# A two-layer hybrid decoder step on one core: the ring of weight slabs with three places in place of four

## The chip, the cores and the metric

The kernel runs on one core of one Trainium2 chip. The metric is device time in microseconds (us) of one execution. Three runs of the kernel before took 2093.45 to 2094.96 us, with a median of 2094.76 us.

## What is computed

Two decoder layers are applied to 256 prompt tokens and to 32 sample tokens (8 sequences of 4), 288 token columns in all, with D_MODEL = 1024 and everything in float32. Each layer normalises, projects with one wide matrix into three token mixers (HGRN2 recurrence, Mamba-2 SSD, dilated attention with a key and value cache for the sample tokens), projects each branch back, adds the branches under sigmoid gates, and applies one output projection. The first layer then has a dense SwiGLU stage, the second a SwiGLU over 8 experts of which each token uses 2.

```python
proj = h @ w_in                       # (L, N_IN), N_IN = 7944 columns
...
mixed = (gates[:, :, 0] * (y_hg @ w_out_hg)
         + gates[:, :, 1] * (y_ssm @ w_out_ssm)
         + gates[:, :, 2] * (y_att @ w_out_att))
out = mixed.astype(h.dtype) @ w_o
...
def swiglu(h, w_up, w_down):
    g, u = jnp.split(h @ w_up, 2, axis=-1)
    return (jax.nn.silu(g) * u) @ w_down
```

Weights are read once each. The slabs of this case carry w_in, the three w_out matrices and w_o of both layers and the dense w_ffn_up and w_ffn_down of the first. The experts' weights go through a ring of their own.

## The kernel before

**Memory.** One SBUF tensor `mem` (L110) holds, one behind the other in each partition, a scratch area `arena` (18816 floats), a second one `over` (16384 floats) and the ring of weight slabs (L113, L114): RING places of SLAB = 2048 floats, 8 KB per partition, 1 MB in all. When the mixers and the dense stage are over, the experts' own ring `eslot` (L119) takes the memory from float 11136 on: MRING = 7 places of 4608 floats, which end exactly where four slab places end. It is bound by progress semaphores, not by RING.

**The slabs.** `plan_slabs` (from L602) lists 122 slabs in the order in which TensorE (PE) uses them. A mixer has 35 of w_in (numbers 0 to 34 in the first layer, 78 to 112 in the second), then two of w_out_hgrn, two of w_out_ssm, one of w_out_att and four of w_o (35 to 43, and 113 to 121). The dense stage has 22 of w_ffn_up and 12 of w_ffn_down (44 to 77). Slab n lies in place n % RING. With each slab goes `last_use`: the PSUM bank whose filling ends the last product on it.

**Loading.** All slab loads are issued by SyncE (SP), in one list of instructions with all other loads and stores of the mixers, and run as one DMA queue. The helper is

```python
def weights_until(n_end):
    for n in range(issued[0], n_end):
        if n >= RING:
            last = last_use[n - RING]
            sp.wait_ge(*(fast_used(last) if last in range(N_FAST) else filled(last)))
        for c0, src in slabs[n]:
            ...
            sp.dma_start(...).then_inc(slab_in[n % RING], 16)      # L722
    issued[0] = max(issued[0], n_end)
```

SP's list is written out by hand. At each point it calls `weights_until(first_slab[L] + RING)` (L754), `weights_until(first_slab[L] + t // 2 + RING)` for a projection step t (L767), and around the attention `weights_until(out0 + RING)` (L820), `+ RING + 1` (L826) and `+ RING + 4` (L835), where out0 is the layer's first w_out slab. Between these stand waits and transfers of other kinds: the states of the recurrences, the cache of keys and values (`load_cache`, L742 to L745), the stores of new keys and values (`store`, L727), and in the first layer three copies of 1 MB and one of 384 KB from DRAM to DRAM (L847, L848) that seed the experts' token buffers. Only the two calls at the end, `weights_until(len(slabs) - 1)` and, after the load of the router's weights (L851), `weights_until(len(slabs))`, have no RING in them. The experts' slabs follow (L871); the first four wait for counts that PE gives when the attention's products and the first w_o tile are done, the next three for all eight w_o tiles.

**Use.** PE takes the slabs in order (`take_slab`, and L1692 for the w_out slabs): it waits for `slab_in`, does the slab's products, and goes on. All PE products go through one helper, L1080, and transposes through L1086. In the attention stage PE works through a hand-written order of score products, transposes of cached keys and `out_tile` products. The first w_out_ssm slab is first used by `out_tile(1, 0)`, in the first of four rounds, though the second w_out_hgrn slab, which is one place ahead of it in the ring, is not used before the third round; the second w_out_ssm slab is used after the fourth.

**VectorE (DVE).** Six w_in slabs of each layer and all dense slabs but two are multiplied by a fast scheme (seven products of half-size blocks for eight), for which DVE first adds blocks of the slab (`mixer_weight_sums`, L2581; `weight_sums`, L3060). DVE therefore waits for a slab too (L2584, L3063), in the dense stage one slab ahead of PE.

Of the kernel before, what the change touches and what calls it, by code (L numbers as in the profile page):

```python
# [12 lines left out]
P = 128  # L13
# [25 lines left out]
PADT = PADW + DB * (TAIL + DS)  # L39
CW = PADT - TAIL  # L40
SLAB = 2048
RING = 4
ESLAB = 4608
MRING = 7
CAP = 96
# [49 lines left out]
def hybrid_decoder(nc, x_prompt, x_sample, state_hgrn, state_ssm, state_conv, cache_kv_w128, cache_kv_w512,  # L95
# [6 lines left out]
    with ctx:  # L102
        def sb(name, shape, dt=F32):
            return ctx.enter_context(nc.sbuf_tensor(name, shape, dt))

        def sem(name):
            return ctx.enter_context(nc.semaphore(name))


        mem = sb("mem", [P, 18816 + 16384 + RING * SLAB])  # L110
        arena = mem[:, 0:18816]
        over = mem[:, 18816:18816 + 16384]
        ring = mem[:, 18816 + 16384:18816 + 16384 + RING * SLAB]  # L113
        slot = [ring[:, i * SLAB:(i + 1) * SLAB] for i in range(RING)]  # L114
        xT = sb("xT", [P, KT, T])
# [206 lines left out]
        bank_drained = [sem(f"bank_drained{i}") for i in range(8)]  # L322
        slab_in = [sem(f"slab_in{i}") for i in range(RING)]
        st_out = sem("st_out")
# [266 lines left out]
        last_use = []  # L591
        slab_dmas, in_slot = [], [0] * RING

# [3 lines left out]
        def add_slab(last, *parts):  # L597
            in_slot[len(slabs) % RING] += len(parts)
            slab_dmas.append(in_slot[len(slabs) % RING])
            slabs.append(parts)  # L600
            last_use.append(last)
# [2861 lines left out]
```

How the kernel before makes its waits and increments, by code:

```python
        def load_rounds(eng, end):  # L641
            eng.wait_ge(rounds_ready, 1)
            eng.reg_load(end, rounds)
# [66 lines left out]
        @block.sync  # L710
# [3 lines left out]
            def weights_until(n_end):  # L714
                for n in range(issued[0], n_end):
                    if n >= RING:
                        last = last_use[n - RING]
                        sp.wait_ge(*(fast_used(last) if last in range(N_FAST) else filled(last)))
                    for c0, src in slabs[n]:
                        k, w = src.shape[1], src.shape[2]
                        sp.dma_start(slot[n % RING][:, c0:c0 + k * w].rearrange("p (k n) -> p k n", k=k),
                                     src).then_inc(slab_in[n % RING], 16)
                issued[0] = max(issued[0], n_end)
# [21 lines left out]
            for b, (t0, n) in enumerate(BLK):
                src = x_prompt[0, t0:t0 + n, :] if t0 < TP else x_sample.rearrange("b i d -> (b i) d")
                sp.dma_start(arena[0:n, b * D:(b + 1) * D], src).then_inc(x_in, 16)
            for L in range(DEPTH):
                ag = first_slab[L] + NS_HG + NS_SSM
                weights_until(first_slab[L] + RING)
                if L > 0:
                    sp.wait_ge(*filled(("dt", L - 1)))
                    sp.wait_ge(stored, 16 * stores[0])
                    sp.wait_ge(*filled(("ssm_s", L - 1, 3, 3)))
                    sp.wait_ge(*drained(("oT", L - 1)))
# [8 lines left out]
                weights_at(AT_KD)
                sp.wait_ge(*filled(("kdtok", L, 2)))
                load_s0(L, 0)
```

## Time and profile before

| what | us |
|---|---|
| median of three runs | 2094.76 |
| the profiled execution's own time | 2095.35 |
| its span, first to last instruction | 2093.6 |
| PE busy | 2061.1 |
| DVE busy | 784.8 |
| ScalarE (ACT) busy | 404.9 |
| GpSimd (POOL) busy | 157.2 |
| DMA, mean over the span | 262 GB/s |

The profile is one execution. The 1.75 us between its span and its own time lie outside the instructions. Times within a view are counted from the first instruction. The stages follow each other: mixer of the first layer to about 487 us, dense stage to about 717 us, mixer of the second layer to about 1200 us, experts to the end. A DMA has two times: when SP issued it, and how long it took from there to landing, which is when its semaphore is full.

### The profile page before, as it was taken

Reading aid. Unit: us, or ns where it says so; the run is one execution under the profiler, and the core shown is the slowest. Engines: PE = TensorE matmul, PEld = TensorE weight load, DVE = VectorE, ACT = ScalarE, POOL = GpSimd, SP = SyncE. Lnnn points to the kernel's source line nnn. Section 1 sums busy time; section 2 is a strip of 40 time slices with the busy share of each in tenths; the row PEclk is TensorE's granted clock in tenths of the full one; section 3 lists DMA queues with packets and bytes.
Section 4 is the critical chain, followed back from the end, with each engine's and each line's share of the span. In section 5 each row is a group of like instructions: output and inputs, shape, how many; then the busy total and the mean of one; then the engine's idle time right before and its main releaser. Section 6 shows DMA issues by size and latency. Waiting matters only on the chain.

```text
span 2093.6 us, 45799 instructions
## 1 busy us (share of the span) xinstructions
PE 2061.1 (98%) x20277; PEld 1372.8 (66%) x20277; DVE 784.8 (37%) x1493; ACT 404.9 (19%) x772; POOL 157.2 (8%) x222
## 2 busy tenths in 40 slices
PE   7999999999999999999999999999999999999998
PEld 5977777778999997777777735353544444444435
DVE  5896333535676578643254310100101010101013
ACT  3423424311221143333342210000000000000000
POOL 3501020000000031112100010000000000000001
PEclk9999999999999999999999999999999999999999
DMA  5434535695554543453477699999999999999996
GB/s 167 142 110 142 172 115 161 191 269 158 147 157 147 159 141 122 128 161 116 151 198 221 257 381 412 409 411 409 412 408 412 407 411 408 403 411 395 413 411 239
DMA packets 287993, 548.81 MB, mean 262 GB/s; under 512 B 12883, under 2 KB 218501, under 8 KB 271348
## 3 DMA queue, kind: packets, MB, share of 16 engines
q1 hardware_dynamic: 279808, 535.85, 70.9%
q10 hardware_dynamic: 6644, 5.58, 0.9%
q0 software_dynamic: 1344, 4.45, 0.6%
q8 instruction: 160, 2.62, 0.5%
q14 instruction: 37, 0.30, 0.0%
HBM read 527.15 MB, written 22.50 MB: 263 GB/s over the span
## 4 chain that ended last, share of the span: by engine, by line
PE 93%; DMA 3%; DVE 2%; POOL 1%; issue 1%; ACT 1%; POOLq 0%; DVEq 0%; ACTq 0%
PE bank L1080 90%; PE bank L1086 3%; DMA mem<-in_w_moe_up_dram 1%; DMA mem<-in_w_moe_down_dram 1%; ACT mem L2057 1%; DVE mem L2543 0%; DVE mem L2880 0%; DVE mem L2547 0%; DVE hflat L2576 0%; POOL quarterm L937 0%; DVE mem L2906 0%; POOL lmask L913 0%; POOL lmask L915 0%; DVE col L2913 0%; DVE hflat L2543 0%
## 5 line engine op out<-in xcount | busy, mean ns | idle before, releaser
L1080 PE MATMUL bank<-mem 128*32 128x256 f32 (+9 forms) x13288 | 1097.9, 387 | 11.9 <-DVE mem L2880 3.5
L1080 PEld LDWEIGHTS bank<-mem 128*32 128x32 f32 (+3 forms) x13288 | 713.6, 128 | 377.6 <-issue 219.6
L1080 PE MATMUL bank<-hflat,mem 128*128 128x288 f32 (+3 forms) x2688 | 572.9, 371 | 0.9 <-ACT hflat L2057 0.7
L1080 PEld LDWEIGHTS bank<-hflat,mem 128*128 128x128 f32 (+2 forms) x2688 | 443.2, 188 | 102.9 <-issue 12.2
L2057 ACT ACTIVATE mem<-bank 128x288 f32<-128x288 f32 (+10 forms) x423 | 180.1, 430 | 818.0 <-PE bank L1080 753.5
L1080 PE MATMUL bank<-mem,steps 128*32 128x384 f32 (+1 forms) x3072 | 289.8, 539 | 0.0
L2543 DVE TENSOR_TENSOR mem<-mem 128x512 f32<-128x512 f32 (+10 forms) x328 | 231.2, 733 | 29.3 <-PE bank L1080 19.1
L1080 PEld LDWEIGHTS bank<-mem,steps 128*32 128x32 f32 x3072 | 102.5, 110 | 184.0 <-issue 181.9
L2547 DVE SCALAR_TENSOR_TENSOR hflat<-hflat,bank 128x512 f32<-128x512 f32 x24 | 15.1, 683 | 411.6 <-ACT hflat L2057 411.6
L2057 ACT ACTIVATE hflat<-bank 128x512 f32<-128x512 f32 (+1 forms) x40 | 19.6, 554 | 571.1 <-PE bank L1080 548.7
L2057 ACT ACTIVATE mem<-mem 128x1152 f32<-128x1152 f32 (+9 forms) x125 | 92.1, 738 | 99.2 <-DVE mem L2635 63.9
L2547 DVE SCALAR_TENSOR_TENSOR mem<-mem,bank 128x288 f32<-128x288 f32 (+1 forms) x73 | 34.1, 486 | 138.5 <-ACT mem L2057 100.2
L1086 PE MATMUL bank<-ident,mem 128*128 128x128 f32 (+3 forms) x503 | 70.5, 279 | 12.7 <-DMA mem<-in_x_sample_dram 6.7
L1086 PEld LDWEIGHTS bank<-ident,mem 128*128 128x128 f32 (+3 forms) x503 | 57.7, 143 | 27.1 <-issue 10.4
L1036 POOL DMA_INDIRECT mem<-yslots,mem x6 | 5.8, 974 | 836.1 <-PE bank L1080 834.6
L2550 DVE SCALAR_TENSOR_TENSOR mem<-mem,bank 128x384 f32<-128x384 f32 (+2 forms) x45 | 18.4, 438 | 107.9 <-PE bank L1080 107.2
L2057 ACT ACT_TABLE_LOAD x41 | 52.6, 1283 | 17.4 <-issue 10.9
L2543 DVE TENSOR_TENSOR mem<-mem,bank 128x256 f32<-128x256 f32 (+2 forms) x92 | 37.5, 408 | 34.7 <-PE bank L1080 32.5
L2550 DVE SCALAR_TENSOR_TENSOR hflat<-hflat,bank 128x512 f32<-128x512 f32 x24 | 15.1, 683 | 77.2 <-PE bank L1080 77.2
L2547 DVE SCALAR_TENSOR_TENSOR mem<-mem 128x288 f32<-128x288 f32 (+3 forms) x45 | 27.5, 611 | 7.5 <-ACT mem L2057 6.0
L1028 POOL TENSOR_TENSOR mem<-mem 128x288 f32<-128x288 f32 x16 | 12.7, 793 | 207.3 <-DVE mem L2547 207.0
L2714 DVE SCALAR_TENSOR_TENSOR mem<-mem,vecs 128x312 f32<-128x312 f32 x48 | 26.2, 545 | 1.7
(250 smaller groups left out, 747.2 us busy)
## 6 DMA issues: line engine op xcount, KB each, us to landing
mem<-in_w_moe_up_dram SPq DMA_DIRECT2D x64, 2048.0 KB, 22.6
mem<-in_w_moe_down_dram SPq DMA_DIRECT2D x56, 2048.0 KB, 23.1
mem<-in_w_moe_up_dram SPq DMA_DIRECT2D x32, 2304.0 KB, 24.7
mem<-in_w_in_dram SPq DMA_DIRECT2D x70, 1024.0 KB, 5.4
mem<-in_w_moe_up_dram SPq DMA_DIRECT2D x16, 1536.0 KB
mem<-in_w_ffn_up_dram SPq DMA_DIRECT2D x44, 512.0 KB, 5.1
mem<-in_cache_kv_w_dram SPq DMA_DIRECT2D x26, 512.0 KB, 4.7
mem<-in_cache_kv_w_dram SPq DMA_DIRECT2D x74, 128.0 KB, 4.6
```

Source lines behind the costliest of these rows:

```text
L1028: say(gp.tensor_tensor(gates[:, m, :], gates[:, m, :], gates[:, 8 + m, :], ALU.add), "two_summed", L, m + 1)
L1036: return gp.indirect_dma_start(dst, None, src, bass.IndirectOffsetOnAxis(ap=slots, axis=0), bounds_check=last_row, oob_is_err=False)
L1080: return mm(out, lhsT, rhs, start=start, stop=stop, skip_group_check=True)
L1086: return nc.tensor.transpose(out, in_, ident[0:k, 0:k])
L2057: return nc.scalar.activation(out, in_, f, **kw)
L2543: return ve.tensor_tensor(out, a, b, op)
L2547: return ve.scalar_tensor_tensor(out, tanh, 1.0, b, ALU.add, ALU.mult)
L2550: return ve.scalar_tensor_tensor(out, a, 0.5, b, ALU.mult, op)
L2714: ins = ve.scalar_tensor_tensor(cv[:, m, 0:CW], xpad[:, m, j:j + CW], w[j], cv[:, m, 0:CW], ALU.mult, ALU.add)
```

## The change

RING becomes 3, and the size of `mem` is written with the number 4, so that it stays as it is and the experts' ring still fits; the last 2048 floats are used by the experts alone. Every expression with RING follows: places n % 3, the wait for `last_use[n - 3]`, three semaphores, and calls of `weights_until` that reach one slab less far, but for the two without RING.

```diff
@@ -39,7 +39,7 @@
 PADT = PADW + DB * (TAIL + DS)
 CW = PADT - TAIL
 SLAB = 2048
-RING = 4
+RING = 3
 ESLAB = 4608
 MRING = 7
 CAP = 96
@@ -107,7 +107,7 @@
             return ctx.enter_context(nc.semaphore(name))
 
 
-        mem = sb("mem", [P, 18816 + 16384 + RING * SLAB])
+        mem = sb("mem", [P, 18816 + 16384 + 4 * SLAB])
         arena = mem[:, 0:18816]
         over = mem[:, 18816:18816 + 16384]
         ring = mem[:, 18816 + 16384:18816 + 16384 + RING * SLAB]
```

## Rows read from the trace of the kernel before

**Rows 1.** The page: span, and busy time of each engine.

```profile
span 2093.6 us, 45799 instructions
...
PE 2061.1 (98%) x20277; PEld 1372.8 (66%) x20277; DVE 784.8 (37%) x1493; ACT 404.9 (19%) x772; POOL 157.2 (8%) x222
```

**Rows 2.** Busy time by stretch: engines, PE clock, DMA share, GB/s; within the experts.

```profile
1300.00:1350.00 50.00, 50.00 (x620) 20.77 (x616) 2.86 (x4) 2.45 (x5) 0.00 (x0) 1.00 1.02 410
```

**Rows 3.** Waits of PE: who waited for whom, total, times, longest.

```profile
PE bank L1086 <- DMA mem<-in_x_sample_dram: 6.7, 1, 6.7
```

**Rows 4.** Line L722, 76 to 100 us: three w_in slabs, nothing else loading.

```profile
DMA to landing us min/median/max: 5.0/5.1/5.2
```

**Rows 5.** Timeline of SP around the first layer's w_out_ssm slabs: start, duration, instruction.

```profile
359.82 0.58 SPq L722 DMA_DIRECT2D mem<-in_w_out_ssm_dram  x1
...
362.94 0.79 SPq L722 DMA_DIRECT2D mem<-in_w_out_ssm_dram  x1
```

**Rows 6.** The w_out_ssm slab issued at 362.94 us.

```profile
DMA to landing us min/median/max: 11.2/11.2/11.2
```

**Rows 7.** Timeline of PE, 369 to 375 us; idle time before it in brackets.

```profile
371.74 2.18 PE L1080 MATMUL bank<-mem 128*128 128x288 f32 x8
...
374.62 0.60 PE L1080 MATMUL bank<-mem 64*128 64x128 f32 x6 [0.27 <-DVE mem L2547]
```

**Rows 8.** Timeline of SP, second layer: the second w_out_ssm slab.

```profile
1058.77 0.59 SPq L722 DMA_DIRECT2D mem<-in_w_out_ssm_dram  x1
```

**Rows 9.** That slab, issued at 1058.77 us.

```profile
DMA to landing us min/median/max: 10.7/10.7/10.7
```

**Rows 10.** Timeline of PE, second layer: first use of the first w_out_ssm slab.

```profile
1067.29 2.18 PE L1080 MATMUL bank<-mem 128*128 128x288 f32 x8
```

**Rows 11.** Timeline of SP, first layer, 434 to 480 us.

```profile
434.44 14.31 SPq L722 DMA_DIRECT2D mem<-in_w_o_dram  x3
...
455.31 1.83 SPq L847 DMA_DIRECT2D xslots<-in_x_prompt_dram  x3
...
457.82 0.58 SPq L722 DMA_DIRECT2D mem<-in_w_o_dram  x1
```

**Rows 12.** The w_o slab issued at 457.82 us.

```profile
DMA to landing us min/median/max: 14.6/14.6/14.6
```

**Rows 13.** Timeline of SP: the load released by the end of the second w_o slab.

```profile
471.66 2.43 SPq L722 DMA_DIRECT2D mem<-in_w_ffn_up_dram  x2
```

**Rows 14.** The first w_o slab of the first layer, issued at 434.44 us.

```profile
DMA to landing us min/median/max: 11.0/11.0/11.0
```

**Rows 15.** Timeline of PE: out_tile(1, 7), eight matmuls, then the w_out_att slab.

```profile
446.17 4.13 PE L1080 MATMUL bank<-mem 128*128 128x288 f32 x16
```

**Rows 16.** Line L722, 505 to 615 us, dense stage: 32 half slabs of 512 KB.

```profile
DMA to landing us min/median/max: 3.8/4.9/5.8
```

**Rows 17.** Timeline of SP, dense stage: four slabs in two halves each.

```profile
525.65 21.58 SPq L722 DMA_DIRECT2D mem<-in_w_ffn_up_dram  x8
```

**Rows 18.** Timeline of DVE, dense stage: the sums of one slab (four of 512).

```profile
532.62 2.62 DVE L2543 TENSOR_TENSOR mem<-mem 128x512 f32<-128x512 f32 x4 [0.21 <-PE bank L1080]
```

**Rows 19.** Timeline of SP, second layer, 1150 to 1158 us.

```profile
1152.64 0.40 SPq L722 DMA_DIRECT2D mem<-in_w_o_dram  x1
1153.30 4.11 SPq L871 DMA_DIRECT2D mem<-in_w_moe_up_dram  x4
```

**Rows 20.** Timeline of PE: the first router tile.

```profile
1160.20 0.67 PE L1080 MATMUL bank<-mem,hflat 128*128 128x8 f32 x6
```

**Rows 21.** Timeline of SP: the experts' fifth to seventh slab.

```profile
1194.27 1.39 SPq L871 DMA_DIRECT2D mem<-in_w_moe_up_dram  x3
```

**Rows 22.** Timeline of PE: first products on the experts' weights.

```profile
1207.73 2.78 PE L1080 MATMUL bank<-mem 128*32 128x512 f32 x24 [0.81 <-ACT mem L2057]
```

**Rows 23.** Timeline of POOL: the last constant that PE's second matmul group waits for.

```profile
23.17 0.15 POOL L951 IOTA mem<- 128x32 int32 x1
```

**Rows 24.** Busy time by stretch, columns as in rows 2: the clock after many short PE gaps.

```profile
2061.80:2065.20 3.40, 3.10 (x32) 2.12 (x35) 0.00 (x0) 0.00 (x0) 0.00 (x0) 0.50 0.96 353
```

## The prediction

> **What bounds the kernel now.** I read the page first: PE is busy for 2061.1 of 2093.6 us [rows 1]. So there is no large wait to lose, and any new wait of PE is added to the time. Next came the waits of PE: its longest, 6.7 us, is the load of the input at the start [rows 3], and no wait for a slab of this ring stands among its entries. The question is thus how much lead each slab load has, and what one place less takes from it. I compared, slab by slab, three times: when SP issued the load, when it landed, and when PE (and, for the block sums, DVE) first used it. In the experts' stage DMA is full too, at 410 GB/s [rows 2], so a late start there would matter and has to be looked at.
>
> **How the schedule moves.** Every call of `weights_until` but two has RING in it, so SP's other loads, stores and waits stay where they are in its list and the slabs move up by one: slab n takes the place that slab n + 1 has now, and waits for the same event, the last use of slab n - 3. The new landing of slab n can be read off the trace: it is that of slab n + 1, since the bytes queued ahead of it are the same. Four cases follow.
>
> **1. Regular stretches (mixers, dense): nothing.** In the dense stage four slabs are issued in 21.58 us [rows 17]; less the 1 us that the last two issues take, that is three intervals, 6.9 us per slab. PE gets a slab issued two slab times ahead, 13.7 us, in place of 20.6. Half a slab lands within 5.8 us at worst [rows 16], and the second half is issued some 0.4 us after the first (my reading of the issue times; 0.6 at most, eight issues being spread over the stretch), which makes 6.2 us, so PE keeps 7 us. DVE is the closer one, because it works one slab ahead: 6.9 - 6.2 leaves 0.7 us. If that cover is gone, there is more behind it: DVE starts its sums at 532.6 and takes 2.62 us [rows 18], while PE wants the first of them one slab time later and after a product on the slab itself, at about 540. DVE could be 4 us late before PE stood still. In the mixers a lone slab of 1 MB lands in 5.1 us [rows 4] and no slab takes PE less than 6.9 us, so PE keeps over 8 us. I put all 31 or so dense intervals and the w_in slabs at 0. The bounds are 0 and, for the sums, a few tenths each in the mixers, where DVE has no other slack.
>
> **2. The first w_out_ssm slab, in both layers: 2.4 and 2.2 us.** Ring order and use differ here. This slab is used in the first attention round and now takes the place of its neighbour, behind a whole set of cache loads. Now: the first slab of the pair is issued at 359.82, the second at 362.94 [rows 5], and the second lands 11.2 us later [rows 6], at 374.1. PE's first product on the first slab starts at 371.74 [rows 7]. After the change it can start at 374.1: 2.4 us late. In the second layer it is 1058.77 [rows 8] + 10.7 [rows 9] = 1069.5, against 1067.29 [rows 10]: 2.2 us. This wait is on the path. PE stands ahead of the product; behind it are four transposes of cached keys, and the next score product waits for the same PSUM bank to be emptied by DVE (the 0.27 us ahead of 374.62 [rows 7]), which itself waits for this product. SP's next cache loads wait for those transposes and shift along. The bound from below is 0, if the landing comes earlier than its neighbour's; from above some 2 us more each, the spread between landings of 5 and 11 us being that of the queue ahead.
>
> **3. The third w_o slab of the first layer: 0.9 us.** It takes the place at 457.82, behind the three 1 MB copies from DRAM to DRAM [rows 11], and lands 14.6 us later [rows 12], at 472.4. The second w_o slab's last product ends at 471.66, as the load shows which it releases [rows 13], and the third slab's first product follows it at about 471.5, since the profile's matmuls overlap a little. So PE waits 0.9 us, between 0 and 2. The second layer has no copies there. The w_out_att slab of the first layer comes close as well: issued at 434.44 [rows 11] with 11.0 us [rows 14] it lands at 445.4, while PE's 16 matmuls from 446.17 on [rows 15] are eight on the branch before and eight on it, so it is wanted at 448.2. It costs 0, with 2.8 us to spare.
>
> **4. The last two calls: nothing.** They have no RING, so the load of the router's weights now stands behind the next-to-last w_o slab, which waits until 1152.64 [rows 19]. The router's first product is at 1160.20 [rows 20]. Small and right behind 1 MB that takes 5.1 us alone [rows 4], the load should land at about 1158 to 1160: 0, bounded by 1 us. The last w_o slab and the experts' first four, issued from 1153.30 on now [rows 19], go out when the second w_o tile is done, at about 1161, 8 us later. Nine MB at 410 GB/s [rows 2] are 23 us, so all have landed by about 1185. The fifth to seventh wait for the end of all w_o tiles in either case, 1194.27 [rows 21], and PE's first product on them is at 1207.73 [rows 22]. The full stretch of DMA begins at the same point as before; the 8 us come out of idle DMA time.
>
> At the start one load of 1 MB less stands in the queue. PE's second group waits for POOL's constants, ready at 23.3 [rows 23], so that gains 0.
>
> **The sum.** 2.4 + 2.2 + 0.9 = 5.5 us, and 0.1 us each from a landing to the start of PE (an allowance) makes 5.8. The profiled execution took 2095.35 us, 0.6 above the median of 2094.76; its span would become 2099.4. Against the median the forecast is 2100.6.
>
> The Trainium skill, page "SBUF — State Buffer", section "The DMA setup-cost knee", gives a transfer a time of about 2 us plus its bytes over 436 GB/s. An estimate from that is 4.4 us for a slab of 1 MB. This trace agrees within 0.7 us for a lone slab and shows 11.2 and 14.6 us for the slabs that count, which stand behind others.
>
> **Rivals.**
> - **No change (0.10), about 2095.** Ends on the other side. Place: the same two w_out_ssm slabs and the w_o slab. If each lands in the 5.1 us of a lone slab [rows 4], the first is there at 368.0, the second at 1063.9 and the w_o slab at 462.9, all before PE. It decides from a landing within 8.8 us of issue on (371.74 - 362.94). Against it: 11.2 and 10.7 in two independent layers. This is also what the page's rule of 4.4 us would give.
> - **Part of the stall is paid back (0.14), 2097 to 2099.** While PE stands, DVE and ACT finish work for which PE would wait a little later. For it: PE's small waits in the attention stage. Against it: the next wait [rows 7] hangs on the stalled product. If some 2 to 4 us of the 5.8 come back, 2096.8 to 2098.8 remain.
> - **The clock falls after a stall (0.15), 2102 to 2107.** After gaps of PE near the end the granted clock is 0.50, the 1.2 GHz level, for 3.4 us [rows 24]. A stretch like that costs PE half its length, 1.7 us; one on top gives 2102.3, two 2104.0, two of twice the length 2107.4.
> - **Dense stage falls behind (0.03), over 2106.** If loads there took over 10 us, each of some 30 slabs would add its excess. Nothing in [rows 16] comes near.
> - I leave 0.03 for faster; no step gives a gain.
>
> **The numbers.** The case of the sum has the rest, 0.55, with a range of its own from 2098.5 to 2103. What a measurement of this kernel can tell from no change is 0.2%, 4.2 us, so 2099.0 is the border. Same is the first rival, nearly all of the second and 0.02 of the main case: 0.25. Slower is 0.72. The range 2096.5 to 2106 leaves out the first rival, the fourth, the top of the third and the gains, together under 0.2.
>
> **What would show it.** PE's waits should have new entries for w_out_ssm, two of 2.2 to 2.5 us, and one for w_o near 472 us; no entries for w_in or w_ffn; DVE's work in the dense stage at the same distance from PE's. The experts' first load should be issued at about 1161 plus 5, and their stage should last as long as now. PE starting that product without a wait in both layers, or an end of the dense stage more than 5 us late, would prove the forecast wrong.

## The result and the profile after

Three places cost 0.3%. The median went from 2094.72 us (7 runs) to 2100.71 us (7 runs, 2099.27 to 2106.18), a ratio of 1.0033 with a 95% interval of 1.0023 to 1.0043. The profiled execution took 2099.31 us, with a span of 2097.6 us, 4.0 us longer than that of before [rows 1].

The waits of PE (who waited for whom, total, times, longest) have two new entries, the second and third line here, and no others that matter:

```profile
PE bank L1086 <- DMA mem<-in_x_sample_dram: 7.3, 1, 7.3
...
PE bank L1080 <- DMA mem<-in_w_out_ssm_dram: 2.8, 2, 1.5
...
PE bank L1080 <- DMA mem<-in_w_o_dram: 1.5, 1, 1.5
```

SP's timeline shows the slab in its neighbour's place. What stood at 359.82 and 362.94 [rows 5] as two w_out_ssm loads is now the second w_out_hgrn slab and the first w_out_ssm slab, with the same set of cache loads between:

```profile
360.41 0.40 SPq L722 DMA_DIRECT2D mem<-in_w_out_hgrn_dram  x1
360.88 0.48 SPq L742 DMA_DIRECT2D hflat<-in_cache_kv_w_dram  x1
361.41 0.58 SPq L743 DMA_DIRECT2D hflat<-in_cache_kv_w_dram  x1
362.03 1.42 SPq L745 DMA_DIRECT2D hflat<-in_cache_kv_w_dram  x2
363.50 0.59 SPq L722 DMA_DIRECT2D mem<-in_w_out_ssm_dram  x1
```

It landed 10.4 us after its issue, at 373.9. PE's timeline in the first layer answers to [rows 7]: the product that followed on the transposes without a gap now has the landing in front of it, and the score product still waits 0.27 us for DVE behind it. So the stall is on the path.

```profile
371.44 0.93 PE L1086 MATMUL bank<-ident,mem 128*128 128x128 f32 x7
373.90 2.21 PE L1080 MATMUL bank<-mem 128*128 128x288 f32 x8 [1.53 <-DMA mem<-in_w_out_ssm_dram]
375.94 0.60 PE L1086 MATMUL bank<-ident,mem 128*128 128x128 f32 x4
376.81 0.46 PE L1080 MATMUL bank<-mem 64*128 64x128 f32 x3 [0.27 <-DVE mem L2547]
```

The same place in the second layer [rows 10], and the third w_o slab of the first [rows 13]:

```profile
1072.57 2.21 PE L1080 MATMUL bank<-mem 128*128 128x288 f32 x8 [1.29 <-DMA mem<-in_w_out_ssm_dram]
...
475.34 1.97 PE L1080 MATMUL bank<-mem 128*128 128x288 f32 x7 [1.51 <-DMA mem<-in_w_o_dram]
```

The w_o slab was issued behind the copies, as before at that place [rows 11], and took 14.9 us:

```profile
457.88 1.83 SPq L847 DMA_DIRECT2D xslots<-in_x_prompt_dram  x3
459.76 0.59 SPq L848 DMA_DIRECT2D yslots<-in_x_prompt_dram  x1
460.39 6.95 SPq L722 DMA_DIRECT2D mem<-in_w_o_dram  x2
```

In the dense stage neither PE nor DVE waits for a slab. DVE's sums, in its timeline, come every 6.86 us, released by PE and not by a landing, as in [rows 18]:

```profile
529.74 2.62 DVE L2543 TENSOR_TENSOR mem<-mem 128x512 f32<-128x512 f32 x4 [0.21 <-PE bank L1080]
...
536.60 2.62 DVE L2543 TENSOR_TENSOR mem<-mem 128x512 f32<-128x512 f32 x4 [0.21 <-PE bank L1080]
```

In the mixers DVE has one wait for a slab that it did not have before, of 0.6 us at 60 us:

```profile
DVE mem L2543 <- DMA mem<-in_w_in_dram: 0.6, 1, 0.6
```

The two executions run the same PE instructions in the same order, so the lag of one behind the other can be followed. It is 0.6 us after the start (PE waited 7.3 us for the input in place of 6.7; x8_ring4_both, with four places, also waited 7.2), 2.2 after the first w_out_ssm product (371.74 against 373.90), 3.9 after the w_o slab, 5.3 after the second w_out_ssm product (1067.29 against 1072.57), 5.8 at the experts' first product (1207.73 [rows 22] against 1213.54), and 4.0 at the end. In the experts' stage PE was as busy in both, as 848 us of it show, before and then after (busy time by stretch, columns as in [rows 2]):

```profile
1207.70:2055.70 848.00, 847.34 (x11113) 375.50 (x11116) 88.45 (x154) 32.87 (x68) 7.79 (x8) 1.00 1.01 407
...
1213.50:2061.50 848.00, 847.59 (x11117) 375.78 (x11121) 88.43 (x154) 32.88 (x68) 7.96 (x8) 1.00 1.02 407
```

Of the 1.8 us that came back after the experts' first product, 1.5 are a difference of clock: the execution of before ran one stretch near its end at 1.2 GHz [rows 24], this one did not. The lag is 5.5 us ahead of that stretch (2062.10 against 2067.62) and 4.0 behind it (2085.25 against 2089.25), as PE's timelines show, before and then after:

```profile
2062.10 22.46 PE L1080 MATMUL bank<-mem 128*32 128x256 f32 x382 [0.78 <-issue]
2085.25 1.15 PE L1080 MATMUL bank<-hflat,mem 32*128 32x256 f32 x16 [0.70 <-ACT hflat L2057]
...
2067.62 20.94 PE L1080 MATMUL bank<-mem 128*32 128x256 f32 x382 [0.34 <-issue]
2089.25 1.15 PE L1080 MATMUL bank<-hflat,mem 32*128 32x256 f32 x16 [0.69 <-ACT hflat L2057]
```

0.5 us of the lag, gained at about 1140, is not explained by a slab. x4_both_ahead has a pause of PE of 0.7 us at that place too, for which its profile names no cause, and is as fast as the kernel before.

### The profile page after: what moved, and what is told of

Read it like the earlier page. It is cut to its first block, busy times and chain, and to the rows that moved or that the text cites. A ratio compares the mean times of both kernels' runs of the same rounds, so it can differ in the third digit from the quotient of the medians.

```text
span 2097.6 us, 45799 instructions
## 1 busy us (share of the span) xinstructions
PE 2061.8 (98%) x20277; PEld 1372.8 (65%) x20277; DVE 784.5 (37%) x1493; ACT 405.3 (19%) x772; POOL 157.3 (7%) x222
## 4 chain that ended last, share of the span: by engine, by line
PE 92%; DMA 3%; DVE 2%; SPq 1%; ACT 1%; issue 1%; ACTq 0%; DVEq 0%
PE bank L1080 89%; PE bank L1086 2%; DMA mem<-in_w_moe_up_dram 1%; DMA mem<-in_w_out_ssm_dram 1%; DMA mem<-in_w_o_dram 1%; ACT mem L2057 1%; DVE mem L2543 0%; SPq L727 0%; DVE mem L2547 0%; ACTq L2411 0%; DMA hv<-in_ssm_d_dram 0%; DVE mem L2880 0%; DVE hflat L2576 0%; SPq L745 0%; ACT L2057 0%
## 5 line engine op out<-in xcount | busy, mean ns | idle before, releaser
L2550 DVE SCALAR_TENSOR_TENSOR xT<-bank,xT 128x288 f32<-128x288 f32 x16 | 7.3, 458 | 53.2 <-PE bank L1080 53.2
```

The source lines that it names most:

```text
L2550: return ve.scalar_tensor_tensor(out, a, 0.5, b, ALU.mult, op)
```

## Experiments

Each kernel ran 5 to 11 times beside the kernel before. Medians stand in us. "Spread" is the lowest to the highest run.

| kernel | median | spread | ratio, 95% interval | PE waits for ring slabs in its profile |
|---|---|---|---|---|
| x1_control | 2101.20 | 2097.27 to 2105.85 | 1.0030 (1.0019 to 1.0041) | 4.2 w_out_ssm, 0.8 w_o |
| x2_ssm_ahead | 2096.94 | 2094.59 to 2099.74 | 1.0011 (1.0002 to 1.0020) | 1.2 w_o |
| x3_wo_ahead | 2101.22 | 2097.37 to 2107.20 | 1.0027 (1.0016 to 1.0039) | 7.2 w_out_ssm |
| x4_both_ahead | 2094.58 | 2093.57 to 2095.59 | 1.0000 (0.9991 to 1.0009) | none |
| x5_ssm_later | 2111.05 | 2108.73 to 2114.59 | 1.0080 (1.0066 to 1.0094) | 10.7 w_out_ssm, 2.4 w_o |
| x6_lead3_places4 | 2101.20 | 2097.86 to 2102.90 | 1.0033 (1.0020 to 1.0045) | 3.7 w_out_ssm, 1.4 w_o |
| x7_dense_lead2 | 2127.09 | 2123.87 to 2129.84 | 1.0156 (1.0142 to 1.0169) | 3.6 w_out_ssm, 2.3 w_o, 0.7 w_ffn_down |
| x8_ring4_both | 2093.89 | 2093.25 to 2095.78 | 0.9999 (0.9990 to 1.0008) | none |

The kernel before had medians of 2094.70 (26 runs, 2093.35 to 2097.72) beside the first four and 2093.99 (16 runs, 2093.09 to 2097.07) beside the last four, which ran on another chip than the first four.

**x1_control.** The changed kernel, nothing edited.

> The changed kernel once more, beside the next three on one chip. Theory A (three late slabs: the first w_out_ssm slab in both layers, the third w_o slab of the first layer): PE shows three waits for these loads, 1.2 to 2.5 us each, 4.3 to 5.8 in sum, and the time is 4 to 8 us above the kernel before. Rival B (the difference is chance between executions): no fixed waits, difference below 2 us. Theory C (a stall also lets PE's clock fall later): executions spread by several us, and the long ones have a mean clock of 0.996 to 0.998 against 1.0 of the short ones.

Theory A holds and B falls: the waits are there again, 6.5 us in the median. The first of them differs from execution to execution, 2.9 us here against 1.5. Here the profile also shows what theory C spoke of. The busy time by stretch (engines, PE clock, DMA share, GB/s) has the clock at half right behind that wait, and PE's timeline has the stalled product at 3.30 us where it was 2.21, and the transposes at 1.06 where they were 0.60. Together these rows are 1.6 us longer. The score product behind them no longer waits 0.27 us for DVE, so that 1.3 us is left on top of the stall.

```profile
368.00:375.50 7.50, 4.63 (x27) 3.62 (x26) 2.18 (x5) 1.83 (x4) 0.00 (x0) 1.00 1.09 290
375.50:378.90 3.40, 3.40 (x12) 2.25 (x12) 0.46 (x1) 0.11 (x1) 0.33 (x1) 0.50 0.98 224
378.90:390.00 11.10, 10.22 (x98) 7.63 (x99) 8.55 (x17) 4.72 (x9) 0.47 (x1) 1.00 0.43 121
```

```profile
374.54 3.30 PE L1080 MATMUL bank<-mem 128*128 128x288 f32 x8 [2.87 <-DMA mem<-in_w_out_ssm_dram]
377.63 1.06 PE L1086 MATMUL bank<-ident,mem 128*128 128x128 f32 x4
```

**x2_ssm_ahead.** Three places, one load moved past one set of cache loads.

```diff
-                load_cache(L, 0, 2)
                 out0 = first_slab[L] + NS_HG + NS_SSM + NS_AG
                 weights_until(out0 + RING)
+                load_cache(L, 0, 2)
```

> Three places; the w_out_ssm load is issued ahead of one set of cache loads instead of behind it, some 2.5 us earlier. Theory A: both w_out_ssm waits of PE (1.5 and 1.3 us) go or fall below 0.5, the w_o wait of 1.5 stays, and the time falls by 2 to 3 us against the control. Rival D (the price is the memory place or the number of loads in flight, not this order): time as the control.

Both w_out_ssm waits are gone and the w_o wait is left, in PE's waits. Issued ahead of the cache loads, the first w_out_ssm slab landed after 9.2 us, against 10.4 and 10.8 behind them:

```profile
PE bank L1086 <- DMA mem<-in_x_sample_dram: 7.2, 1, 7.2
...
PE bank L1080 <- DMA mem<-in_w_o_dram: 1.2, 1, 1.2
```

The time fell by 4.3 us against the control, more than the 2 to 3 expected. The expectation took the waits of one profile, 2.8 us; those of the control were 4.2, and its profile had the clock's part besides. How the 4.3 us divide between the two is not measured.

**x3_wo_ahead.** Three places, the third w_o slab ahead of the copies.

```diff
                 if L == 0:
+                    weights_until(out0 + RING + 5)
                     for i in range(3):
                         sp.dma_start(xslots...
```

> Three places; in the first layer the third w_o slab is issued ahead of the copies from DRAM to DRAM. Theory A: its wait of PE (1.5 us, with 1.7 us of shift) goes, the two w_out_ssm waits stay, and the time falls by 1.5 to 2 us. Rival D: time as the control.

The expected 1.5 to 2 us did not come. The w_o wait went from the profile, but the time did not move (2101.22 against 2101.20). Taken alone this decides nothing for or against the term: the first w_out_ssm load landed 13.6 us after issue in this profile, against 10.4 and 10.8 in the two others, its wait was 5.0 us, and such differences of 2 to 3 us are larger than the term. Nor is this profile a typical one: it is of the slowest of the seven executions, 2107.20 us, and has two falls of the clock besides, at about 1207 and 1222 us, where PE waits for no slab. Whether the edit has a part in that longer landing is not shown; it touches nothing ahead of it in time. The pair of x2 and x4 is cleaner, since there no w_out_ssm wait is left to vary.

**x4_both_ahead.** Three places and both edits.

> Three places, both loads moved ahead. Theory A: no wait of PE for a slab of the ring is left beyond 0.5 us, and the time is that of the kernel before within 1.5 us, 4 to 6 below the control. If theory C holds, the spread between executions shrinks too, to about 3 us. Rival D or E (a margin lost elsewhere, in the dense stage above all): 2 us or more stay.

The time of the kernel before is back, 2094.58 against 2094.70, with no wait of PE for a slab of the ring. The third w_o slab, ahead of the copies, landed after 7.2 us, against 14.7 behind them in x2. Against x2 the w_o edit is worth 2.4 us in the medians, though its wait in the profile of x2 was 1.2; that profile is of an execution of 2094.95 us, one of the fastest of x2, and where the rest of the 2.4 us lies is not shown. And the spread shrinks to 2 us from 8.6: theory C holds as far as that the spread comes with the stalls. Rival E, a loss elsewhere, falls: 2 us would lie outside the interval, which is 1.9 us wide to either side.

**x5_ssm_later.** Three places, `weights_until(out0 + RING)` moved from before `kvtok` is waited for to behind `load_cache(L, 1, 0)`, one more set of cache loads.

```diff
                 out0 = first_slab[L] + NS_HG + NS_SSM + NS_AG
-                weights_until(out0 + RING)
                 sp.wait_ge(*filled(("kvtok", L, AG - 1, 2)))
                 load_cache(L, 1, 0)
+                weights_until(out0 + RING)
```

> Three places; the w_out_ssm load is issued behind one more set of cache loads, about 2.5 us later. Theory A (the lateness of this load is paid one for one): both w_out_ssm waits of PE grow by 2 to 3 us, to about 4 each, and the time is 4 to 6 us above the changed kernel, near 2105. Rival F (part of a stall is absorbed by DVE and ACT catching up): less than 2 us in sum.

The time is 17.1 us above the kernel before on the same chip, where the control was 6.5 above: 10 us more, twice what was expected. PE's waits:

```profile
PE bank L1080 <- DMA mem<-in_w_out_ssm_dram: 10.7, 2, 5.9
...
PE bank L1080 <- DMA mem<-in_w_o_dram: 2.4, 1, 2.4
```

The two waits grew from 4.2 to 10.7 us, 6.5 and not 5, and the w_o wait to 2.4. Around the end of each w_out_ssm wait, and behind it, the clock is at half for 6.8 us, as two stretches of this profile show (same columns), so each costs PE more on top. Rival F, absorption, falls: the three waits grew by 8.1 us together and the time by more.

```profile
375.00:381.80 6.80, 3.91 (x8) 2.72 (x9) 0.00 (x0) 0.00 (x0) 0.00 (x0) 0.50 0.60 180
1081.60:1088.30 6.70, 5.58 (x17) 4.00 (x18) 0.45 (x1) 0.42 (x1) 0.64 (x1) 0.50 0.46 128
```

**x6_lead3_places4.** Four places in memory, with the times of three.

```diff
 RING = 4
+LEAD = 3
...
-                    if n >= RING:
-                        last = last_use[n - RING]
+                    if n >= LEAD:
+                        last = last_use[n - LEAD]
...
-                weights_until(out0 + RING)
+                weights_until(out0 + LEAD)
```

and so in the four other calls.

> Four places in memory, but each load waits for the slab three before it and is issued at the point of the changed kernel. Theory A (only the times of the loads matter): the same three waits of PE and the time of the changed kernel within 1 us. Rival D (which memory a slab lies in matters): the time of the kernel before.

The median is that of the control (2101.20 both; 7.2 us above the kernel before on its chip, the control 6.5 on its own), and the same three waits are there, 3.7 and 1.4 us against 4.2 and 0.8. Where a slab lies makes no difference here; when its load goes out does. Rival D falls.

**x7_dense_lead2.** Three places, one slab time less lead in the dense stage: each load from slab 47 to slab 77 also waits until the slab two before it is used up.

```diff
                         sp.wait_ge(*(fast_used(last) if last in range(N_FAST) else filled(last)))
+                    if NS_MIX + PLAIN < n < NS_MIX + NS_DENSE:
+                        last = last_use[n - 2]
+                        sp.wait_ge(*(fast_used(last) if last in range(N_FAST) else filled(last)))
```

> Three places, and in the dense stage each load from the second fast slab on also waits for the slab two before it, so it is issued one slab time, 6.9 us, later. By the margins of the prediction (0.7 us left to DVE, and some 4 us of DVE's lateness before PE stands) DVE's sums start about 6 us late, and PE loses 0 to 1 us per slab: 0 to 8 us in the stage if the later sums come just in time, up to 30 if not. Rival E (the dense stage is already at its edge with three places): 60 us or more.

It cost 26.4 us against the changed kernel, near the upper end of the expected 0 to 30. DVE's timeline has the landings ahead of its sums:

```profile
524.27 2.62 DVE L2546 TENSOR_TENSOR mem<-mem 128x512 f32<-128x512 f32 x4 [4.62 <-DMA mem<-in_w_ffn_up_dram]
...
531.00 2.62 DVE L2546 TENSOR_TENSOR mem<-mem 128x512 f32<-128x512 f32 x4 [2.11 <-DMA mem<-in_w_ffn_up_dram]
```

PE itself waits for one of these loads only, a w_ffn_down slab, 0.7 us. In its waits the late sums appear at second hand, through ACT and the PSUM banks that it empties after DVE:

```profile
PE bank L1083 <- ACT mem L2060: 17.4, 16, 1.8
...
PE bank L1083 <- DVE mem L2553: 2.9, 2, 2.6
```

So the cover that the prediction named is real and is less than one slab time thick: with the lead of three places there is none of this, with one slab time less it is used up. My bound of 4 us of lateness of DVE counted only PE's need for the sums. That the lateness reached PE through the work of DVE and ACT on the banks behind them is read from these waits and not tested by itself.

**x8_ring4_both.** Four places and both edits.

> Four places, both loads moved ahead as in the pair for three places. Theory A: in the kernel before no slab is late, so the time is that of the kernel before within 1 us. If this is faster, the moved loads bring something of their own (cache loads or copies at a better time).

2093.89 against 2093.99: the moved loads bring nothing of their own that a measurement within 0.1% could tell. They only replace the lead that the fourth place gave.

## Why the prediction was right, and where its sizes were off

**The schedule moves by one slab** held: slab n was issued at its neighbour's place in every part read, and x6 gives the same time from the times alone.

**Term 1, regular stretches: 0.** Held. PE has no wait for w_in or w_ffn, and DVE's sums in the dense stage are in the same rhythm. DVE's one wait for w_in, 0.6 us, is of the size that the bounds allowed for; x4 has one of 1.2 us and is as fast as the kernel before. The margin of the dense stage was tested by x7, and the second part of it, the 4 us of lateness that PE was to bear, did not hold there.

**Term 2, w_out_ssm: 2.4 and 2.2 us.** The place and the path were right (x2, x5). The size is not a constant, as the term had it. Five profiles with this schedule have 1.5, 2.9, 5.0, 2.1 and 2.0 us in the first layer, and 1.3, 1.4, 2.2, 1.6 and 1.6 in the second. The 5.0 us of x3 are beyond the upper bound of 2.4 + 2. The term was read off one landing of 11.2 us; in the first layer the landings of these five ranged from 10.4 to 13.6. It also took the time from the issue to PE's need as fixed, 8.8 us (371.74 - 362.94); it ranged from 8.0 to 9.0, and the 2.9 us of the control are 10.8 less 8.0. In the profile after, both waits were under the term.

**Term 3, the third w_o slab: 0.9 us.** The wait was 1.5 us in the profile after and 0.8, 1.2, 1.4, 2.3 and 2.4 in x1, x2, x6, x7 and x5, and 2.4 us lie between the medians of x2 and x4: the term stood at the low end of what came, and its upper bound of 2 was passed twice. The w_out_att slab waited nowhere, as forecast.

**Term 4, the last calls: 0.** Held. The router's weights went out at 1158.91 and landed 6.6 us later, at 1165.5, 0.5 us before the router's first product at 1166.02. The experts' first load stands at 1166.84, as SP's timeline shows, and the next three at 1200.09, 5.8 us later than in [rows 21], as far as PE had fallen behind by then.

```profile
1158.45 0.41 SPq L722 DMA_DIRECT2D mem<-in_w_o_dram  x1
1158.91 0.58 SPq L851 DMA_DIRECT2D mem<-in_w_router_dram  x1
1166.21 0.37 SPq L722 DMA_DIRECT2D mem<-in_w_o_dram  x1
1166.84 2.04 SPq L871 DMA_DIRECT2D mem<-in_w_moe_up_dram  x4
```

**The sum.** 5.8 us was forecast and 6.0 measured in the median, closer than the terms deserve: in part that is luck. In the profile after the three waits are 4.3 us, 1.2 under the 5.5. The third rival, the fall of the clock behind a stall, I had put as a case apart, with a chance of 0.15. In truth it comes with the main case in some executions. This schedule (the changed kernel, x1 and x6) ran 21 times. Five runs had a mean granted clock of 1.000 and took 2097.86 to 2100.09 us; four had 0.996 and took 2105.01 to 2106.18. The kernel before took 2093.09 to 2094.66 us in 14 runs at 1.000, and 2096.41 and 2097.00 in two at 0.996. So by the medians of the runs at 1.000, 2099.31 and 2093.80, 5.5 us are there without a fall of the clock, and the longest runs are those with the lowest clock. How the 6.0 us of the median divide is not measured apart; each stall of x5 shows both at once.

**The rivals.** "No change" fell with the landings of 9.7 to 14.9 us for the slabs that count. The Trainium skill, page "SBUF — State Buffer", section "The DMA setup-cost knee", gives a slab of 1 MB an estimated 4.4 us. The lone slab of [rows 4] took 5.1 us, but these took more, and the queue ahead of them made the difference: the w_o slab landed after 14.7 us behind the copies (x2) and after 7.2 ahead of them (x4). "Part is paid back" fell with x5; 0.3 us behind one stall of x1 is all that was seen of it. Its range has a slip of 0.2: 2 to 4 us off 2100.6 are 2096.6 to 2098.6, not 2096.8 to 2098.8. "Dense stage falls behind" fell, and x7 shows that it would have come with one place less.

## What to carry to other kernels

The depth of a ring is not a number for the whole kernel: find the few slabs whose use is out of step with their order, or whose load stands behind foreign transfers, and read what one place less leaves each of them. Here three loads of 122 carried the whole cost, and moving two lines of the issue list made three places as good as four (x4_both_ahead, with 8 KB per partition free in the mixers and the dense stage). Take the landing time of the load that has the same queue in front of it, not that of a lone load, and expect it to vary by some us between executions.

## What was not expected of the hardware

A stall of PE of 2 to 3 us can cost more than itself. In six profiles with late w_out_ssm slabs the granted clock went to half at the end of or just behind the waits of 2.1, 2.2, 2.9, 4.7, 5.0 and 5.9 us, for 3.4 or 6.8 us, and not behind six of 1.3 to 2.0 us. At the w_o slab, between other neighbours, it fell behind a wait of 2.3 us and not behind one of 2.4, so the length of the wait alone does not decide. One stretch of 3.4 us cost 1.3 us in the control, once the 0.3 us given back is taken off. The Trainium skill, page "TensorE: Matmul & The Clock Gate", section "HAM oscillation — how this bites in real kernels", describes a kernel whose clock fell in its waits for DMA, in every step of its loop. These traces agree that such waits can bring the clock down, and differ in that 11 of the 18 waits for late w_out_ssm and w_o slabs here did not.
